# Cached keys of eight decode requests: transposed in 32x32 blocks by VectorE instead of in 128x128 blocks by TensorE

### Which function is being tuned?

```python
past_ckv = cache_ckv[j][page_table].reshape(DB, -1, KV_LORA)   # 8 requests x 1024 x 256
past_kpe = cache_kpe[j][page_table].reshape(DB, -1, QK_ROPE)   # 8 requests x 1024 x 32
ckv_all = jnp.concatenate([past_ckv, ckv_s], axis=1)
kpe_all = jnp.concatenate([past_kpe, kpe_s], axis=1)

def mla_attend(q_nope, q_pe, q_pos, k_pos, ckv, kpe, w_uk, w_uv):
    q_lat = jnp.einsum('bqhn,chn->bqhc', q_nope, w_uk)
    s = jnp.einsum('bqhc,btc->bhqt', q_lat, ckv) + jnp.einsum('bqhr,btr->bhqt', q_pe, kpe)
    s = s.astype(jnp.float32) * ATTN_SCALE
    mask = k_pos[None, :] <= q_pos[:, None]
    s = jnp.where(mask[None, None], s, -1e30)
    p = jax.nn.softmax(s, axis=-1).astype(ckv.dtype)
    o_lat = jnp.einsum('bhqt,btc->bqhc', p, ckv)
    return jnp.einsum('bqhc,chv->bqhv', o_lat, w_uv)
```

### Which lines change?

The pages are gathered in DRAM during the dense layer. The sync queue, after each dense step's loads from the fourth on, copies one request's latents into `latents_by_quarter` (piece length 64 floats); GpSimd's queue copies the rows as they are (`latents_gathered`, pieces of 8 KB) and the rotary parts (`rotary_gathered`, pieces of 32 floats). In the attention stage a request is read back as rows `CC`, as latents `LC` with a quarter of the 256 dimensions on each group of 32 partitions, and as three copies of the rotary parts `LR`. VectorE transposes `LC` and `LR` in place in 32x32 blocks, ScalarE makes the high parts and VectorE the low parts from SBUF, at a stride of two floats for the latents; the latent dimensions are paired even and odd instead of lower and upper half, and the weights follow. The 24 transposes of a request by TensorE are gone, and the copy of the rotary parts by GpSimd. Scores have two sets of banks: those of `b+1` are computed ahead of the probabilities of `b`. At the end of the kernel the residual of the first tile is added by TensorE in PSUM, and its square and its normalisation are read from there. The router's matmuls start after half of a tile's transpose is copied out.

```diff
-KC = KL + 3 * ROPE
 NPG = PAST // PAGE
+BLK = 32
+NG = PAST // BLK
+CQ = KL // 4
...
+    CKD = nc.dram_tensor("latents_gathered", (NB * PAST, KL), F32, kind="Internal").ap()
+    LCD = nc.dram_tensor("latents_by_quarter", (NB, BLK, 4, NG, CQ), F32, kind="Internal").ap()
+    KPD = nc.dram_tensor("rotary_gathered", (NB, BLK, NG, ROPE), F32, kind="Internal").ap()
...
         sp.dma_start(WR[:, :, :], a["moe_w_router"][0].rearrange("(k p) n -> p k n", p=P)).then_inc(small_in, 16)
         sp.dma_start(BR[:, :], a["moe_b_router"][0:1, :].partition_broadcast(TT)).then_inc(small_in, 16)
+        nphys = a["cache_ckv"].shape[1]
+
+        def gather_pages(b):
+
+            with sp.Fori(0, NPG) as i:
+                page = sp.value_load(PAGES[0:1, b * NPG:(b + 1) * NPG][:, bass.ds(i, 1)], min_val=0, max_val=nphys - 1)
+                sp.dma_start(LCD[b].rearrange("i q (n g) c -> n (i q) g c", n=NPG)[bass.ds(i, 1)].rearrange("e x g c -> (e x) g c"),
+                             a["cache_ckv"][0].rearrange("n (g i) (q c) -> n (i q) g c", i=BLK, q=4)[bass.ds(page, 1)]
+                             .rearrange("e x g c -> (e x) g c")).then_inc(quarters_gathered, 16)
+
         sp.wait_ge(x_pooled, NT)
-        sp.dma_start(G[0][:, :], a["g_mix"][1:2, :].partition_broadcast(TT)).then_inc(later_gain_in, 16)
+        sp.wait_ge(gains_in, 16)
+        sp.dma_start(G[0][:, :], a["g_mix"][1:2, :].partition_broadcast(TT)).then_inc(gains_in, 16)
+        sp.wait_ge(small_in, 16 * 6)
         for c in range(RING_D, NC):
             load_dense(sp, c, c % RING_D)
+            gather_pages(c - RING_D)
...
+        def load_rows(b):
+
+            sp.dma_start(CC[b % 2][:, :, :], CKD[b * PAST:(b + 1) * PAST, :].rearrange("(n p) c -> p n c", p=P))\
+              .then_inc(cache_in[b % 2], 16)
+
+        def load_latents(b):
+
+            i = keys_tile(b)
+            for q in range(4):
+                sp.dma_start(LC[i][q * BLK:(q + 1) * BLK, :, :], LCD[b, :, q]).then_inc(keys_in[i], 16)
+
+        def load_rotary(b):
+
+            i = keys_tile(b)
+            for h in range(2):
+                for q in range(3):
+                    sp.dma_start(LR[i][h][q * BLK:(q + 1) * BLK, :, :], KPD[b, :, h * NG // 2:(h + 1) * NG // 2]).then_inc(keys_in[i], 16)
+
+        sp.wait_ge(quarters_gathered, 16 * NPG * NB)
+        sp.wait_ge(rows_gathered, 16 * 2 * NPG * NB)
         sp.wait_ge(q_mm, 3 * NT)
-        for b in range(2):
...
+        load_latents(0)
+        load_rotary(0)
+        load_rows(0)
...
+        load_latents(1)
+        load_latents(2)
         for b in range(NB):
             sp.dma_start(KNEW[:, b, :], KVN[b * NS:(b + 1) * NS, 0, 0:KL]).then_inc(knew_in, 16)
+        sp.wait_ge(d_cte_dve, 3)
+        load_rows(1)
+        sp.wait_ge(v_ev, 6)
+        sp.wait_ge(ql_ev, 7)
+        sp.wait_ge(knew_in, 16 * NB)
+        sp.wait_ge(stored, 16 * (3 + 2 * NT))
+        load_rotary(1)
+        load_rotary(2)
         sp.wait_ge(s_oc, H // 2)
         sp.wait_ge(ql_ev, 5)
-        sp.dma_start(WO[:, :, :], a["mla_w_o"][0].rearrange("(k p) n -> p k n", p=P)).then_inc(wo_in, 16)
-        for b in range(3, NB):
-            sp.wait_ge(d_o, b - 2)
-            load_cache(b)
+        sp.dma_start(WO[:, :, :], a["mla_w_o"][0].rearrange("(k p) n -> p k n", p=P)).then_inc(wukvo_in, 16)
+        for b in range(2, NB):
+            if b + 1 < NB:
+                sp.wait_ge(d_cte_dve, 3 * b)
+                load_latents(b + 1)
+                load_rotary(b + 1)
+            sp.wait_ge(d_o, b - 1)
+            load_rows(b)
...
+        nphys = a["cache_ckv"].shape[1]
+        for b in range(NB):
+            with pool.Fori(0, NPG) as i:
+                page = pool.value_load(PAGES[0:1, b * NPG:(b + 1) * NPG][:, bass.ds(i, 1)], min_val=0, max_val=nphys - 1)
+                pool.dma_start(CKD[b * PAST:(b + 1) * PAST, :].rearrange("(n a r) c -> n a (r c)", n=NPG, a=16)[bass.ds(i, 1)]
+                             .rearrange("e a x -> (e a) x"),
+                             a["cache_ckv"][0].rearrange("n (a r) c -> n a (r c)", a=16)[bass.ds(page, 1)]
+                             .rearrange("e a x -> (e a) x")).then_inc(rows_gathered, 16)
+                pool.dma_start(KPD[b].rearrange("i (n g) r -> i n g r", n=NPG)[:, bass.ds(i, 1)].rearrange("i e g r -> i (e g) r"),
+                             a["cache_kpe"][0].rearrange("n (g i) r -> n i g r", i=BLK)[bass.ds(page, 1)]
+                             .rearrange("e i g r -> (e i) g r")).then_inc(rows_gathered, 16)
...
         for h in range(H):
             nc.gpsimd.tensor_copy(KT[NOPE:QH, h, :], KPT[NOPE:QH, SMP:T]).then_inc(kpe_copied, 1)
-        for b in range(NB):
-            pool.wait_ge(kpe_copied, H + b)
-            pool.wait_ge(cache_in[b % 3], 16 * 2 * NPG * (b // 3 + 1))
-            nc.gpsimd.tensor_copy(CC[b % 3][:, :, KL + ROPE:KC].rearrange("p n (i r) -> p n i r", i=2),
...
+        def keys_high(b, c):
+
+            act.wait_ge(keys_turned, 2 * b + (1 if b and c == 2 else 2))
+            if b >= 2:
+                act.wait_ge(d_s, b - 1)
+            if c < 2:
+                nc.scalar.copy(CTH[b % 2][:, c, :].rearrange("p (g i) -> p g i", i=BLK),
+                               LC[keys_tile(b)][:, :, c:CQ:2]).then_inc(d_cte_act, 1)
+            else:
+                for h in range(2):
+                    ins = nc.scalar.copy(CTR[b % 2][:, h * 512:(h + 1) * 512], LR[keys_tile(b)][h][:, :, :].rearrange("r g i -> r (g i)"))
+                ins.then_inc(d_cte_act, 1)
...
-            if b + 1 < NB:
-                for g in range(3):
-                    cache_out(b + 1, g)
+        def probabilities(b):
+
...
-            nc.scalar.activation(PD[:, 0:PAST], PS[:, 0:2, :].rearrange("p b n -> p (b n)"), ACT.Exp, scale=SCALE,
...
-            if b + 1 < NB:
-                cache_out(b + 1, 3)
+
+        act.wait_ge(s_mm, NAU)
+        keys_high(1, 2)
+        probabilities(0)
+        for b in range(NB):
+            if b and b + 2 < NB:
+                for c in KEY_PARTS:
+                    keys_high(b + 2, c)
             act.wait_ge(d_pt, 3 * b + 1)
-            nc.scalar.copy(PDT[:, 0:4, :].rearrange("p a q -> p (a q)"), PS[:, turn_bank("probs", b, 0), :]).then_inc(d_ptc_act, 1)
-            if b + 1 < NB:
-                cache_out(b + 1, 4)
-                cache_out(b + 1, 5)
+            nc.scalar.copy(PDT[:, 0:4, :].rearrange("p a q -> p (a q)"), PS[:, score_bank(b, 0), :]).then_inc(d_ptc_act, 1)
             if b:
                 latent_out(b - 1)
+            else:
+                act.wait_ge(s_o, NAU)
+                for c in (0, 1):
+                    keys_high(1, c)
...
-        for t in range(NT):
-            square(4, t, x_added, t + 1)
+        act.wait_ge(back_mm, 1)
+        nc.scalar.activation(SCR[0:TT, :], summed_tile(), ACT.Square, scale=1 / 32, accum_out=SS[:, 12:13]).then_inc(squares, 1)
+        for t in range(1, NT):
...
+        def turn_latents(b):
+
+            i = keys_tile(b)
+            dve.wait_ge(keys_in[i], 16 * 10 * ((b + 1) // 2) if b else 16 * 10)
+            blocks = LC[i][:, :, :].rearrange("p g (j c) -> p g c j", c=2)
+            V_.transpose(blocks, blocks).then_inc(keys_turned, 1)
+
+        def turn_rotary(b):
+
+            i = keys_tile(b)
+            dve.wait_ge(keys_in[i], 16 * 10 * ((b + 1) // 2) if b else 16 * 10)
+            for h in range(2):
+                flat = LR[i][h][:, :, :].rearrange("r g i -> r (g i)")
+                ins = V_.transpose(flat, flat)
...
+        for n in range(2):
             query_latents_low(n)
             values_out(n)
         dve.wait_ge(operand_high, 5)
...
         V_.tensor_tensor(high, QTR[NOPE:QH, :, 0:SMP].rearrange("p h (b s) -> p h b s", b=NB), high.bitcast(F32),
                          ALU.subtract).then_inc(ql_ev, 1)
+        keys_low(0, 2)
+        query_latents_low(2)
+        values_out(2)
+        keys_low(0, 0)
+        keys_low(0, 1)
+        query_latents_low(3)
+        values_out(3)
         dve.wait_ge(operand_high, 10)
         V_.tensor_tensor(NKL[:, :, :], CKT[:, :, 0:SMP], NKH[:, :, :].bitcast(F32), ALU.subtract).then_inc(ql_ev, 1)
...
-            V_.tensor_scalar(OL[:, :], PS[:, 7, 0:KL], DS[:, 7:8], None, ALU.mult).then_inc(d_ol, 1)
-
-        for b in range(NB):
...
-                latent_output(b - 1)
+            V_.tensor_scalar(OL[:, :].rearrange("p (c n) -> p c n", c=2), PS[:, 7, 0:KL].rearrange("p (n c) -> p c n", c=2),
+                             DS[:, 7:8], None, ALU.mult).then_inc(d_ol, 1)
+
...
-            if b + 1 < NB:
-                for g in range(4):
-                    cache_out(b + 1, g)
+
+        score_max(0)
+        for b in range(NB):
+            if b and b + 2 < NB:
+                turn_rotary(b + 2)
+                turn_latents(b + 2)
             dve.wait_ge(d_exp, 2 * b + 2)
             link(V_.tensor_tensor(DS[:, 6:7], DS[:, 4:5], DS[:, 5:6], ALU.add))
```

(204 more changed lines are left out.)

89 lines of the change are left out of this document (38 added, 51 removed).

### What did one profiled run look like?

One profiled execution on the slowest core, in us unless ns is written; L12 is line 12 of the kernel. 1 busy time (PEld: TensorE's weight loads), 2 busy tenths in 40 slices (PEclk: granted clock), 3 DMA queues, 4 the chain that ended last, 5 costly groups with the idle time before them and its releaser, 6 DMA issues.

```text
span 1393.7 us, 19523 instructions
## 1 busy us (share of the span) xinstructions
PE 1345.1 (97%) x6994; PEld 1115.1 (80%) x6994; DVE 956.1 (69%) x923; ACT 797.3 (57%) x789; POOL 100.9 (7%) x128
## 2 busy tenths in 40 slices
PE   8799999989999999979999999999999999999995
PEld 6799999978767777568888888888888888888884
DVE  6534343455365444257888988888888888898886
ACT  4423232334555333136777777777777777777773
POOL 3100000002200000120001001010010010100101
PEclk9899999999999999969999999999999999999998
DMA  9543444221221321578999999999999999999991
GB/s 289 190 161 119 152 125 145 79 104 50 55 51 66 111 72 43 201 270 318 376 362 368 401 377 374 384 368 400 376 368 406 369 373 393 371 389 378 367 336 38
DMA packets 137302, 354.59 MB, mean 254 GB/s; under 512 B 18411, under 2 KB 54843, under 8 KB 137251
## 3 DMA queue, kind: packets, MB, share of 16 engines
q1 hardware_dynamic: 133643, 341.92, 66.9%
q0 software_dynamic: 3616, 12.09, 3.0%
HBM read 344.93 MB, written 9.20 MB: 254 GB/s over the span
## 4 chain that ended last, share of the span: by engine, by line
PE 92%; DVE 4%; ACT 2%; issue 1%; POOL 1%; DMA 0%; DVEq 0%; POOLq 0%; ACTq 0%
PE PS L1607 25%; PE PS L1608 25%; PE PS L1609 25%; PE PS L1923 3%; PE PS L1992 2%; PE PS L2061 1%; PE PS L1832 1%; PE PS L1899 1%; PE PS L2015 1%; PE PS L1600 1%; ACT SCR L747 1%; PE PS L1808 1%; PE PS L1878 1%; PE PS L1889 1%; PE PS L1781 1%
## 5 line engine op out<-in xcount | busy, mean ns | idle before, releaser
L1089 DVE TENSOR_TENSOR LOW<-RAW,UH 128x2048 fp32r<-128x2048 f32 x275 | 627.9, 2291 | 141.7 <-ACT UH L739 141.7
L739 ACT CAST UH<-RAW 128x2048 fp32r<-128x2048 f32 x275 | 526.3, 1915 | 247.1 <-PE PS L1609 247.1
L1607 PE MATMUL PS<-UH,XH 128*128 128x512 f32 (+1 forms) x768 | 288.7, 376 | 1.4 <-DVE XL L1485 1.4
L1608 PE MATMUL PS<-LOW,XH 128*128 128x512 f32 (+1 forms) x768 | 286.9, 374 | 0.0
L1609 PE MATMUL PS<-UH,XL 128*128 128x512 f32 (+1 forms) x768 | 286.1, 373 | 0.0
L1607 PEld LDWEIGHTS PS<-UH,XH 128*128 128x128 f32 x768 | 145.1, 189 | 27.4 <-DVE XL L1485 1.8
L1609 PEld LDWEIGHTS PS<-UH,XL 128*128 128x128 f32 x768 | 144.9, 189 | 25.9
L1608 PEld LDWEIGHTS PS<-LOW,XH 128*128 128x128 f32 x768 | 145.2, 189 | 24.6
L1607 PE MATMUL PS<-UH,ATH 128*128 128x512 f32 x352 | 137.9, 392 | 1.9 <-DVE ATL L1501 1.9
L1609 PE MATMUL PS<-UH,ATL 128*128 128x512 f32 x352 | 137.2, 390 | 0.0
L1608 PE MATMUL PS<-LOW,ATH 128*128 128x512 f32 x352 | 137.0, 389 | 0.0
(11 more groups left out here) (325 smaller groups left out, 1687.9 us busy)
## 6 DMA issues: line engine op xcount, KB each, us to landing
RAW<-in_moe_w_down SPq DMA_DIRECT2D x88, 1024.0 KB, 6.1
RAW<-in_moe_w_gate SPq DMA_DIRECT2D x64, 1024.0 KB, 5.5
RAW<-in_moe_w_up SPq DMA_DIRECT2D x64, 1024.0 KB, 5.6
RAW<-in_moe_w_gate SPq DMA_DIRECT2D x24, 768.0 KB, 7.7
RAW<-in_moe_w_up SPq DMA_DIRECT2D x24, 768.0 KB, 8.1
PAIR<-in_ffn_w_gate SPq DMA_DIRECT2D x11, 1024.0 KB, 5.5
PAIR<-in_ffn_w_up SPq DMA_DIRECT2D x11, 1024.0 KB, 8.5
RAW<-in_ffn_w_down SPq DMA_DIRECT2D x11, 1024.0 KB, 5.0
```

The source lines that it names most:

```text
L739: nc.scalar.copy(dst, src).then_inc(unit_high, 1)
L1089: V_.tensor_tensor(dst, src, high.bitcast(F32), ALU.subtract).then_inc(unit_low, 1)
L1607: mm(out, wh, xh, start=start, stop=False, skip_group_check=True)
L1608: mm(out, wh, xl, start=False, stop=False, skip_group_check=True)
```

### How long did it take before?

| | us |
|---|---|
| median of 3 runs | 1400.47 (1400.15 to 1404.69) |
| profiled execution, its own time | 1395.32 |
| its span in the profile | 1393.7 |
| TensorE busy, whole span | 1345.1 (97%) |
| VectorE, ScalarE, GpSimd busy | 956.1, 797.3, 100.9 |
| chain that ended last: share of TensorE | 92% |
| DMA engines busy in 100 to 300 us / in the decode loop | 0.37 / 0.19 |

### What did the forecast say?

TensorE was taken to bound the decode loop. The terms -17 - 3 + 2 + 6 - 1 = -13 us, with 1 us more for the router, about 14, gave 1386 us, 8 times in 10 between 1375 and 1403.

### Faster or slower?

The kernel now needs 1.2% less time.

The changed kernel takes 1385.8 us (median of 4 runs, 1384.6 to 1387.12); the kernel before, beside it, 1402.58 us (4 runs, 1400.15 to 1404.8). The ratio is 0.9881, with a 95% interval of 0.9857 to 0.9905. Repeated with more runs, the same pair gave 1385.56 and 1397.61 us, 0.9912 (0.9883 to 0.9942). So the gain is between 12 and 17 us. The kernel before spreads more (1395.11 to 1407.86 in 19 runs) than the changed one (1383.12 to 1387.12 in 8).

What follows compares the result with a forecast made beforehand.

Steps and rivals of the forecast that it cites:

- TensorE sets the end, and its transposes of keys are the gain: Decode loop: TensorE busy 96.08 of 96.80 us; removing 144 key transposes saves 2.9 us a request, 17 us for six.
- Three us from the stage before the loop: Before the decode loop: the first request's keys are no longer turned by TensorE there, which saves another 3 us.
- VectorE goes to 10.5 us a request and stays under TensorE: Decode loop: added transposes, estimated 3.4 us, take VectorE from 7 to some 10.5 us a request, under TensorE's 13.2.
- 0.3 us a request for the tight order, 2 us in all: Decode loop: the next request's scores wait for maximum, splits and transposes in series; costs 0.3 us a request.
- Six us of waiting at the loop's start: Start of decode loop: second and third requests' keys are turned only after the prompt's attention; TensorE waits 6 us.
- The dense layer hides the gathers: Dense layer: gathers of 8.4 MB, 8.4 MB and 1 MB should fit behind TensorE, DMA engines being busy 0.37.
- The strongest way to a loss: Dense layer: small pieces delay weights, or GpSimd's normalisation; 4 us in each of eight steps, about 1418 us; slower 0.18.
- One us at the end, and one for the router's earlier start: Kernel's end loses one addition from its chain, about 1 us; the router's earlier start gives 1 us more.

### Why was the prediction right, and which of its steps were not?

The forecast was 1386 us, 14 less than before. Measured were 1385.8 us, 16.8 less than the kernel before beside it, and 1385.56 us, 12.0 less, in the repeat. The mechanism was right. That the time is met within 1 us is luck: the kernel before moved by 5 us between the two comparisons, and two terms of the sum were each some 2 us too small and cancelled (below).

- **TensorE sets the end, and its transposes of keys are the gain.** Right, and this is the main cause: with 24 transposes that nobody needs put back on TensorE in each of six requests, the changed kernel took 1400.08 us against 1385.56, 1.0012 times the kernel before. Each set lasts 2.84 us. In the traces of the two kernels the six requests from the second product to the eighth take 79.7 us in place of 97.4. The forecast counted seven sets (six at 2.9 us, and 3 us ahead of the loop); eight are gone. The second request's was left out.
- **A condition was missing.** The forecast took TensorE for the only bound of the decode loop (96.08 us busy in 96.80). The sync queue was full beside it: 16 page loads a request, a page every 2.03 us, 16.3 us. With three quarters of the transposes from the third request on cut from the kernel before and the loads left, a request still took 16.33 us and six took 97.24 in place of 97.43. The gathers in DRAM, which the forecast treated only as a cost, leave 11 issues a request (4 for latents, 6 for rotary parts, 1 for rows), which take the queue 5.4 us (484.41 to 489.86 us in the trace). With the page loads left as they were, less work for TensorE gave the traced loop nothing. The number came out right because the change did both. A row of busy times has no entry for issuing DMAs; the waits of the sync queue show it, by their absence.
- **Three us from the stage before the loop, where the first request's keys were turned.** Right: 3.6 us less (135.29 to 131.65 in the traces), and TensorE's busy time there fell by 3.3 us (128.85 to 125.54).
- **VectorE goes to 10.5 us a request and stays under TensorE.** Right: 10.1 to 11.1 us. The transposes took 3.6 us where 3.4 was estimated, and the low parts 3.8 where 3.4 was.
- **0.3 us a request for the tight order, 2 us in all.** Measured 1.8 us, but all of it in two requests, not spread. With VectorE's transposes cut short, six requests took 77.9 us in place of 79.7. The chain of the kernel after shows how such a request loses it (start, us, what):

```profile
497.26 1.92 PE PS L2034 x4
499.18 0.02 issue
499.20 0.69 DVE X L1460
499.89 0.40 DVE OL L1465
500.28 1.21 DVE LR L1362 x2
501.49 2.20 DVE LC L1354
...
504.75 1.13 ACT CTH L959
505.88 0.48 ACT PDT L1034
506.36 0.28 ACT OLT L950
506.64 0.14 issue
506.77 3.69 PE PS L2080 x16
```

  VectorE adds a piece of the output projection to `X` first, so it waits for TensorE's last matmul of that piece. Everything behind it is late by that: the latent output, the two transposes, and ScalarE's high parts, which stand ahead of its copy of the transposed probabilities, which TensorE needs.
- **Six us of waiting at the loop's start.** Too little: from the prompt's last probability to the second product it is 8.7 us more. The wait that was charged, for the third request's keys, came as charged (5.70 us). A second one was left out, 3.87 us for the first request's exponential. In the kernel before, the transposes of the second request's keys ran there and left 1.5 us idle (1.12 in their midst, 0.39 behind them). Of the kernel after, then of the kernel before:

```profile
452.37 1.94 PE L2067 MATMUL PS<-CN,PD 128*128 128x128 f32 x8 [3.87 <-ACT PD L1023]
471.06 0.77 PE L1733 MATMUL PS<-CTH,QLH 128*128 128x512 f32 x1 [5.70 <-DVE CTL L1390]
```

```profile
452.68 1.09 PE L1978 MATMUL PS<-CN,PD 128*128 128x128 f32 x8 [0.39 <-ACT PD L959]
```

  All of the 8.7 us is idle time: TensorE was idle 1.8 us in this part before and 10.4 after, and busy 27.4 and 27.5. Its busy time did not fall, though 48 transposes went and a piece of the output projection moved behind the second product. The third request's scores came in (some 4 us), and the clock fell, which the forecast also left out. TensorE, at a granted 1.00 (2.4 GHz) before each wait, comes out of it at 0.50 (1.2 GHz), for over 5 us after the first and 4.5 us after the second. Behind the first, the transposes of the probabilities took 1.94 us in place of 1.09 and the product 5.23 in place of 3.69, 2.4 us together. With the second wait filled by transposes the clock stayed at 1.00 and the scores took 4.06 us in place of 6.10, 2.0 us less. The Trainium skill's "TensorE: Matmul & The Clock Gate", in the section "Why this matters for your kernels", says that a gap between bursts of matmuls sends the clock back to half; by that rule, the trace agrees, 0.50 after the gap and 1.00 without it.
- **The dense layer hides the gathers.** Right: added to the kernel before, they gave a ratio of 1.0002 (0.9982 to 1.0022), and the dense layer's stretch is 275.76 us with them and 275.72 without, with the DMA share at 0.67 in place of 0.37. The strongest way to a loss, weights arriving late behind small pieces, did not happen. The Trainium skill's "DMA: Bandwidth & Descriptors", section "Specifications", gives 512 bytes as the smallest transfer for full rate. The pieces here are 256 and 128 bytes; whether they are slow for their size no run here isolates, and there was room for them.
- **One us at the end, and one for the router's earlier start.** Both are there, though the table hides them. From the last expert matmul to the end it is 14.70 to 14.78 us in five traces with the new end and 15.42 to 15.58 in three with the old, 0.8 us less. From the first matmul of the values behind the decode loop to the last of the router it is 30.4 to 31.4 us in the same five and 32.5 to 33.9 in the three, some 2 us less. But from the eighth product to that first matmul of the values it is 8.4 us in place of 5.8, since a piece of the output projection (1.8 us) stands there now. So the whole stretch from the eighth product on, 823.8 to 825.7 us in the five and 823.7 to 826.1 in the three, shows no difference.

The decode stage as a whole, from the prompt's last probability to the eighth product, went from 126.7 to 117.6 us, 9.0 us less. The forecast had 9 too: 17 less 2 and 6. TensorE's busy time in the stage fell by 19.1 us (124.1 to 105.0) where the forecast had 17, and its idle time grew by 10.1 us (2.6 to 12.6) where it had 8. The work that was left out, the second request's transposes, and the wait that opened in their place came to nearly the same.

### What carries over to other kernels?

Before taking work off the busiest engine, look for a second full resource in the same stretch, and count the queue that issues the DMAs among them: its time per issue times the number of issues a step, against the step's length. Page-wise loads with computed addresses can be gathered in DRAM under an earlier stage that has DMA time to spare, and then read back with a few large issues. Work taken off an engine leaves a hole where it had covered a wait; look at what each removed piece ran beside. And a wait that the change brings costs TensorE more than its length if the clock falls in it, as here in waits of 3.9 and 5.7 us: charge the matmuls behind it at half the clock, or fill the wait.

### What did the runs show of the hardware that was not expected?

- One pass of VectorE over 2048 fp32 elements on 128 partitions took nearly the same time as a transpose in 32x32 blocks at a stride of two floats (2267 ns) and as a subtraction of two dense operands (2292 ns).
- A pair of page loads issued from the sync queue, with the page number read in a loop, took 2.03 us of that queue for 144 KB. GpSimd's queue took 2.25 us a page for its two copies (issues of latents at 59.55, 61.80, 64.06 us), and was done with 64 pages at 202 us, under the dense layer.
- The changed kernel is steadier: 1383.1 to 1387.1 us in 8 runs, against 1395.1 to 1407.9 in 19 of the kernel before. Why is open. With the 24 transposes put back on TensorE and the few large loads kept, it spread again (1396.2 to 1407.8 in 10 runs), so a full sync queue alone does not explain it.
